# FFN gate and up projections by Strassen's seven products in a hybrid decoder step

## The diff under test

The first turn of each layer stays as it was. From the second turn on, gate and up are computed by Strassen's scheme with seven products in place of eight: the contraction (1024) is cut into two halves of four blocks of 128, the 256 features into two blocks of 128, and the tokens into quarters of 258, of which two (0 and 2, or 1 and 3) make one half. A product is 4 contraction blocks by 2 quarters by 3 passes, 24 matmuls of 258 columns. VectorE forms the four sums of weight blocks per matrix (in the raw weights), and once a layer the sums of token halves (`t1`, `t2`, `t3`, and one more that replaces a part of `hH` and `hL`, made on GpSimd). Weights are cut into high and low in pieces of 128x512 in a ring of six, 18 pieces a turn (7 for gate, 7 for up, 4 for down). Two banks hold one product; ScalarE copies a bank pair to SBUF (`kept`), and VectorE adds it to another pair (`outputs`), applies the norm's factor (`scaled`) and multiplies gate by up. The down projection goes by quarters of 258 tokens through eight banks, except in the last turn, which goes by thirds as before. In the diff, blank lines are left out.

```diff
+TURNS = FG - 1
+W_FFN = (UNITS, UNITS + 3 * TURNS)
+ALL_UNITS = UNITS + 6 * TURNS
+RING = 6
+QT = T // 4
+A_PIECES, A_PRODS, A_DOWN = 18, 14, 32
+PIECE_SOURCE = (0, 1, 2, 0, 3, 1, 4)
+BANK_A, BANK_B, BANK_E = (0, 6), 2, 4
+DOWN_BANKS = (0, 1, 4, 5, 2, 3, 6, 7)
+DOWN_QUARTERS = (0, 2, 1, 3)
...
+    def halves(h, r, c_):
+        return h[:, 4 * r:4 * r + 4, :].rearrange("p k (b c n) -> p c k b n", b=2, c=2)[:, c_]
+    def columns_of(h, f, c_):
+        return h[:, f, :].rearrange("p (b c n) -> p c b n", b=2, c=2)[:, c_]
+    def pair(b):
+        return ps[:, b:b + 2, 0:QT]
+    def a_source(m, piece):
+        k = PIECE_SOURCE[piece % 7]
+        return aS[:, :] if k == 4 else raw[m][:, k * 4 * P:(k + 1) * 4 * P]
...
+            def turn_loads(i, n, last=False):
+                pool.wait_ge(a_ready, AU + turns(i, n, A_PIECES, 7))
+                turn_load(i, n, 2)
+                if last:
+                    return
+                pool.wait_ge(a_ready, AU + turns(i, n, A_PIECES, 14))
+                turn_load(i + 1, n, 1)
+                pool.wait_ge(a_ready, AU + turns(i, n, A_PIECES, 18))
+                turn_load(i + 1, n, 0)
+            def ffn_loads(n, u0):
+                first_loads(n, u0)
+                with pool.Fori(1, TURNS) as i:
+                    turn_loads(i, n)
+                turn_loads(TURNS, n, True)
...
+            def piece_hi(i, n, q):
+                unit = min(q // 7, 2)
+                if unit == 2:
+                    act.wait_ge(a_loaded[0], turns(i, n, 32, 32))
+                    source = raw[0][:, (q - 14) * 4 * P:(q - 13) * 4 * P]
+                else:
+                    source = a_source(unit, q)
+                    if q % 7 in (0, 1, 4):
+                        act.wait_ge(a_loaded[unit], turns(i, n, 16 * (2 - unit), 16))
+                    else:
+                        act.wait_ge(s_step, AU + turns(i, n, 8, 4 * unit + {2: 2, 3: 3, 5: 4, 6: 1}[q % 7]))
+                act.activation(pH[q % RING][:, :], source, ACT.Copy).then_inc(a_hi, 1)
+            def ring_free(i, n, q, j0):
+                if q >= RING:
+                    act.wait_ge(prod_done, AU + turns(i, n, A_PRODS, q - RING + 1))
+                elif j0 is not None:
+                    act.wait_ge(job_done, j0 + (12 if q < 2 else FFN_J))
+                elif q < 2:
+                    act.wait_ge(prod_done, AU + turns(i, n, A_PRODS, q - 1))
+                else:
+                    act.wait_ge(down_done, 4 * AU + downs(i, n, 0))
+            def cut_pieces(i, n, qs, j0=None):
+                for q in qs:
+                    ring_free(i, n, q, j0)
+                    piece_hi(i, n, q)
+            def kept(i, n, unit, k):
+                bank = (BANK_A[unit], BANK_E, BANK_A[unit], BANK_B)[k]
+                act.wait_ge(prod_done, AU + turns(i, n, A_PRODS, 7 * unit + (1, 3, 4, 6)[k]))
+                act.wait_ge(c_done, AU + turns(i, n, 8, 4 * unit + (-1, 0, 1, 2)[k]))
+                act.activation((aE if k == 1 else aX)[:, :, :], pair(bank), ACT.Copy).then_inc(e_kept, 1)
+            def gate(i, n, k):
+                act.wait_ge(c_scaled, 2 * AU + turns(i, n, 8, k + 1))
+                g = columns_of(hG, k % 2, k // 2)
+                act.activation(g, g, ACT.Silu).then_inc(g_silu, 1)
+            def hidden_hi(i, n, k):
+                act.wait_ge(u_prod, 2 * AU + turns(i, n, 4, k + 1))
+                act.activation(columns_of(hidH, k % 2, k // 2), columns_of(hG, k % 2, k // 2), ACT.Copy).then_inc(w_hi, 1)
...
+            def ffn_turn(i, n, j0=None, last=False):
+                cut_pieces(i, n, range(2, 6), j0)
+                if j0 is not None:
+                    t_cut(n, 3, t1H[:, :, :, :], t1[:, :, :, :])
+                kept(i, n, 0, 0)
+                cut_pieces(i, n, range(6, 8))
+                kept(i, n, 0, 1)
+                cut_pieces(i, n, range(8, 9))
+                gate(i, n, 0)
+                kept(i, n, 0, 2)
+                cut_pieces(i, n, range(9, 11))
+                gate(i, n, 1)
+                kept(i, n, 0, 3)
+                cut_pieces(i, n, range(11, 13))
+                gate(i, n, 2)
+                gate(i, n, 3)
+                kept(i, n, 1, 0)
+                cut_pieces(i, n, range(13, 15))
+                hidden_hi(i, n, 0)
+                kept(i, n, 1, 1)
+                cut_pieces(i, n, range(15, 16))
+                kept(i, n, 1, 2)
+                cut_pieces(i, n, range(16, 18))
+                kept(i, n, 1, 3)
+                for k in range(1, 4):
+                    hidden_hi(i, n, k)
                 if not last:
-                    cut_hi(u0 + 3, j0 + 12, i, 3, FFN_J)
-                    cut_hi(u0 + 4, j0 + 12, i, 3, FFN_J)
-            ffn_turn(0, J_FFN0, U_FFN0, 1)
-            with act.Fori(1, FG) as i:
-                ffn_turn(i, J_FFN0, U_FFN0)
+                    cut_pieces(i + 1, n, range(2))
...
+            def token_parts(m, kc, b):
+                c_ = b if m in (0, 1) else None
+                if m in (2, 3, 6):
+                    return [x_[:, kc, b, :] for x_ in {2: (t3H, t3L), 3: (t2H, t2L), 6: (t1H, t1L)}[m]]
+                row, q = {0: (0, 2 * b), 1: (4, 2 * b), 4: (0, 2 * b + 1), 5: (4, 2 * b + 1)}[m]
+                return [x_[:, row + kc, quarter(q)] for x_ in (hH, hL)]
+            def product(i, n, unit, m):
+                q = 7 * unit + m
+                pe.wait_ge(a_ready, AU + turns(i, n, A_PIECES, q + 1))
+                bank = BANK_B if m in (1, 5) else BANK_E if m in (2, 4) else BANK_A[unit]
+                for b in range(2):
+                    for kc in range(4):
+                        h_, l_ = token_parts(m, kc, b)
+                        a_, r_ = [x_[q % RING][:, kc * P:(kc + 1) * P] for x_ in (pH, pL)]
+                        for y_, (lhs, rhs) in enumerate(((a_, h_), (a_, l_), (r_, h_))):
+                            mm = pe.matmul(pair(bank)[:, b, :], lhs, rhs, start=(m in (0, 1, 2, 5) and kc == 0 and y_ == 0),
+                                           stop=(kc == 3 and y_ == 2), skip_group_check=True)
+                mm.then_inc(prod_done, 1)
+            def ffn_turn(i, n, j0=None, last=None, n_next=None):
+                if j0 is not None:
+                    for b in range(NB):
+                        pe.wait_ge(drained[(j0 + b) % NB], drain(j0 + FFN_J - NB + b))
+                for unit in range(2):
+                    if unit == 0 and j0 is None:
+                        pe.wait_ge(down_drained, 4 * AU + downs(i, n, -6))
+                    if unit == 1 and j0 is None:
+                        pe.wait_ge(down_drained, 4 * AU + downs(i, n, 0))
+                    product(i, n, unit, 0)
+                    if unit == 0 and j0 is None:
+                        pe.wait_ge(down_drained, 4 * AU + downs(i, n, -2))
+                    if unit == 1:
+                        pe.wait_ge(e_kept, AU + turns(i, n, 8, 4))
+                    product(i, n, unit, 1)
+                    if j0 is not None and unit == 0:
+                        pe.wait_ge(t_ready, STOOD + 4 * n + 1)
+                    if unit == 1:
+                        pe.wait_ge(c_done, AU + turns(i, n, 8, 2))
+                    product(i, n, unit, 2)
+                    if j0 is not None and unit == 0:
+                        pe.wait_ge(t_ready, STOOD + 4 * n + 2)
+                    pe.wait_ge(e_kept, AU + turns(i, n, 8, 4 * unit + 1))
+                    product(i, n, unit, 3)
+                    if j0 is not None and unit == 0:
+                        pe.wait_ge(t_ready, STOOD + 4 * n + 3)
+                    pe.wait_ge(e_kept, AU + turns(i, n, 8, 4 * unit + 2))
+                    product(i, n, unit, 4)
+                    pe.wait_ge(c_done, AU + turns(i, n, 8, 4 * unit + 1))
+                    product(i, n, unit, 5)
+                    if j0 is not None and unit == 0:
+                        pe.wait_ge(t_ready, STOOD + 4 * n + 4)
+                    pe.wait_ge(e_kept, AU + turns(i, n, 8, 4 * unit + 3))
+                    product(i, n, unit, 6)
+                pe.wait_ge(a_ready, AU + turns(i, n, A_PIECES, 18))
+                pe.wait_ge(c_done, AU + turns(i, n, 8, 6))
+                pe.wait_ge(e_kept, AU + turns(i, n, 8, 8))
+                if last is not None:
+                    for x, t in enumerate(T_ORDER):
+                        for d in range(KC):
+                            if x == 0 and d == 0:
+                                pe.wait_ge(c_done, AU + turns(i, n, 8, 8))
+                                pe.wait_ge(w_ready, 2 * AU + turns(i, n, 4, 4))
+                            j = last + x * KC + d
+                            s = (14 + d // 2) % RING
+                            wv = [[x_[s][:, k * 2 * P + d % 2 * P:k * 2 * P + d % 2 * P + P] for x_ in (pH, pL)] for k in range(2)]
+                            passes(ps[:, bank_free(j), 0:TS], wv, [[x_[:, k, tok(t)] for x_ in (hidH, hidL)] for k in range(2)])\
```

(254 more changed lines are left out.)

195 lines of the change are left out of this document (115 added, 80 removed).

## The program it belongs to

```python
def swiglu(h, w_gate, w_up, w_down):
    return (jax.nn.silu(h @ w_gate) * (h @ w_up)) @ w_down

for i in range(DEPTH):                       # DEPTH = 2
    hp = rmsnorm(xp, mix_norm[i])
    hs = rmsnorm(xs, mix_norm[i])
    ...                                      # mixer A (attention) or B (retention) for prompt and samples
    xp = xp + yp
    xs = xs + ys
    xp = xp + swiglu(rmsnorm(xp, ffn_norm[i]), f_w_gate[i], f_w_up[i], f_w_down[i])
    xs = xs + swiglu(rmsnorm(xs, ffn_norm[i]), f_w_gate[i], f_w_up[i], f_w_down[i])
```

## Baseline

| what | value |
|---|---|
| median of 3 runs | 3174.03 us (3172.45 to 3177.16) |
| profiled execution, span | 3174.5 us |
| TensorE matmul busy | 3091.1 us (97%) |
| VectorE busy | 1573.0 us (50%) |
| ScalarE busy | 871.7 us (27%) |
| GpSimd busy | 202.8 us (6%) |
| TensorE's share of the chain that ended last | 87% |
| mean granted TensorE clock | 0.991 of full speed |

### Its profile

The page is one execution under the profiler, slowest core; times in us unless marked ns, Lnnn a source line. Parts: engine busy times, 40 slices in busy tenths (PEclk is TensorE's granted clock), DMA queues, the critical chain, the costliest instruction groups (busy, mean ns, idle before and its releaser), DMA issues.

```text
span 3174.5 us, 51614 instructions
## 1 busy us (share of the span) xinstructions
PE 3091.1 (97%) x20426; PEld 2890.9 (91%) x20426; DVE 1573.0 (50%) x3331; ACT 871.7 (27%) x2230; POOL 202.8 (6%) x271
## 2 busy tenths in 40 slices
PE   9999999689999999999999999999999999999999
PEld 7877878669999999999899998888889999999999
DVE  6574737557444454448131322366766454444454
ACT  6343436643111111114222121433444111111110
POOL 0000001012000000003000000011112000000000
PEclk9999999989999999999999999999999999999999
DMA  6222256567111111111313232567661111111111
GB/s 232 92 91 101 74 182 194 159 255 275 61 40 40 40 57 49 53 40 41 116 59 128 83 101 96 181 218 227 207 219 54 40 53 53 53 40 40 40 40 53
DMA packets 152985, 331.18 MB, mean 104 GB/s; under 512 B 18736, under 2 KB 72144, under 8 KB 136904
## 3 DMA queue, kind: packets, MB, share of 16 engines
q1 hardware_dynamic: 134984, 200.20, 18.9%
q0 software_dynamic: 17856, 128.98, 11.8%
HBM read 255.16 MB, written 101.76 MB: 112 GB/s over the span
## 4 chain that ended last, share of the span: by engine, by line
PE 87%; DVE 4%; DMA 4%; SPq 2%; ACT 2%; issue 1%; DVEq 0%; ACTq 0%
PE ps L1065 64%; PE ps L1087 17%; PE ps L1205 1%; DMA ret_s<-zS 1%; DMA chunk<-g_cols 1%; PE ps L1078 1%; PE ps L1388 1%; PE ps L1166 1%; DMA cb<-acc_rows 1%; PE ps L1184 1%; SPq L508 1%; PE ps L1383 0%; ACT sc L839 0%; DVE sc L1554 0%; DVE hL L1443 0%
## 5 line engine op out<-in xcount | busy, mean ns | idle before, releaser
L1065 PE MATMUL ps<-hH,wH 128*128 128x344 f32 x2880 | 921.0, 320 | 2.8 <-issue 2.1
L1065 PE MATMUL ps<-hH,wL 128*128 128x344 f32 x2880 | 919.0, 319 | 0.0
L1065 PE MATMUL ps<-hL,wH 128*128 128x344 f32 x2880 | 918.3, 319 | 0.0
L1065 PEld LDWEIGHTS ps<-hH,wH 128*128 128x128 f32 x2880 | 541.8, 188 | 4.9 <-issue 3.5
L1065 PEld LDWEIGHTS ps<-hH,wL 128*128 128x128 f32 x2880 | 541.0, 188 | 0.0
L1065 PEld LDWEIGHTS ps<-hL,wH 128*128 128x128 f32 x2880 | 540.0, 187 | 0.7
L1437 DVE TENSOR_TENSOR wL<-raw,wH 128x2048 fp32r<-128x2048 f32 x121 | 278.7, 2303 | 337.3 <-ACT wH L740 337.1
L740 ACT ACTIVATE wH<-raw 128x2048 fp32r<-128x2048 f32 x122 | 231.2, 1910 | 745.2 <-PE ps L1065 661.0
L1065 PE MATMUL ps<-hidH,wH 128*128 128x344 f32 x1056 | 339.1, 321 | 0.0
L1065 PE MATMUL ps<-hidH,wL 128*128 128x344 f32 x1056 | 338.2, 320 | 0.0
L1065 PE MATMUL ps<-hidL,wH 128*128 128x344 f32 x1056 | 338.1, 320 | 0.0
(11 more groups left out here) (199 smaller groups left out, 3689.1 us busy)
## 6 DMA issues: line engine op xcount, KB each, us to landing
raw<-in_w POOLq DMA_DIRECT2D x122, 1024.0 KB, 5.2
qkv_rows<-ot SPq DMA_DIRECT2D x72, 256.0 KB, 2.0
zS<-in_state_in SPq DMA_DIRECT2D x32, 512.0 KB, 4.6
ret_s<-zS SPq DMA_DIRECT2D x32, 512.0 KB, 5.4
kv_s<-in_cache SPq DMA_DIRECT2D x2, 8160.0 KB
qkv<-qkv_rows SPq DMA_DIRECT2D x48, 256.0 KB, 4.1
g_cols<-rw SPq DMA_DIRECT2D x48, 172.0 KB, 2.8
v_rows<-rw SPq DMA_DIRECT2D x32, 256.0 KB, 2.1
```

The lines of the kernel that those rows point to most:

```text
L1065: mm = pe.matmul(out, lhs[k][a], rhs[k][b], start=(k == 0 and q == 0), stop=(k == n - 1 and q == 2))
```

## A guess before measuring

The prediction took TensorE to bound the kernel where the change acts: 3174 us, less 90 over 20 turns, plus 14 (8 of new TensorE waits and 3 for each layer's first turn), made 3098 us, range 3072 to 3160.

## Timing with the edit

The edit saved 1.7% of the run time.

The changed kernel took 3122.49 us (median, 3116.67 to 3123.85) against 3173.95 us before: 51.5 us less, a ratio of 0.9833, 95% interval [0.9819, 0.9847]. The forecast was 3098 us, range 3072 to 3160.

A forecast was written before the change was run, and what follows sets the result against it.

The forecast's parts named there:

- The price of a matmul of 258 columns: In the 20 changed turns: 120 ns each, so 528 cost 63.4 us, 4.5 us less a turn, 90 us in all.
- the bound for a load: For TensorE's weight loads: at most 119 ns each, from 23 matmuls of 64 columns with own loads in 2.73 us.
- The rival: In the turns: a matmul costs 128 ns, saving nothing; VectorE adds 1.5 us of waits each; 3200 us; slower had 0.15.
- Steady turns: In the 20 turns: VectorE, busy about 48 of 63 us, adds 0.4 us of TensorE waits each, 8 us.
- the sum: Whole kernel: 3174 us before, less 90 for cheaper turns, plus 14 for waits and first turns, gives 3098 us.
- each layer's first turn: In the first turn of each layer: the extra token sums cost 3 us.
- same: Whole kernel: the outcome of an unchanged time, chance 0.04, beside faster 0.81 and slower 0.15.

## Afterwards

### Why the forecast was right, and what it missed

The kernel is faster because TensorE, which bounds it, has an eighth less of gate and up to compute: seven products in place of eight. With one product in each seven run twice, so eight as in the plain scheme, the kernel took 3239.75 us, 117 us more than the changed one and 2% more than before; by the price of the matmuls it is 20 turns x 48 matmuls x 0.1199 us = 115 us. Dropping the eighth product is the whole gain; quarters, ring and further work on VectorE together only cost.

The price of a matmul of 258 columns was forecast as 120 ns, as the point where a stream nearly proportional to columns (157 ns at 344, 0.23 us at 512) meets weight loads of at most 119 ns. It is 119.9 ns: 4169 matmuls in 500 us of steady turns. The number was right; that the two meet there was not. The run of 23 matmuls of 64 columns, which gave the bound for a load, took 2.73 us, and its first seven took 0.94 us in the kernel before:
```profile
499.82 0.94 PE L1205 MATMUL ps<-qkv,pt 128*128 128x64 f32 x7
```
So the sixteen between lie 0.112 us apart, below 119.9, while the straight line through the two wider widths gives 120. By these rows it is the columns that set the price. The rival, that weight load and stream hinder each other so that one costs 128 ns and nothing is saved, did not come. The Trainium skill, "TensorE: Matmul & The Clock Gate", section Back-to-back issue gap, gives columns / 2.4 GHz + 2.5 ns at full clock for matmuls issued by themselves, an estimate of 110 ns for 258 columns, and says that in a stream of weight loads and matmuls both set the distance. The trace has 9% more than the formula, and the measurement decides.

Steady turns were forecast with 0.4 us of waits each, 8 us in all, because VectorE would be busy 48 of 63 us. It is busy 350 of 500 us, 44 of 63, and TensorE is busy 500 of 500: these waits are none. The bare matmuls are worth 67.9 - 528 x 0.1199 = 4.6 us a turn, 93 us over the 20 with the last turns counted by themselves (336 x 0.1199 + 144 x 0.157). Measured were 51.5 us, so some 41 us went, where the sum had allowed 14.

The term that was mis-sized is each layer's first turn, put at 3 us for the token sums; it cost some 15. The 144 matmuls of its down projection, 22.6 us at 157 ns, took 38 us. Ten operations of 2064 elements, 2.3 us each at best, stand in VectorE's queue there between those that free TensorE's banks; VectorE is busy 36.8 of the 38 us, and TensorE waits 20.9 us for its adds in the two layers. About half of this comes from GpSimd, which made one of the sums beside them: while it ran, a VectorE operation took 5.71 us in place of 2.30, another 3.47 in place of 0.69. With GpSimd's part nearly taken out the waits for the adds in the down projection fell from 19.3 to 9.7 us and the kernel took 3110.81 us, 11.7 less; with all token sums nearly taken out it took 3092.67 us, 29.8 less, 14.9 a layer. Most of the shortfall is here.

A second term was not in the sum at all: the last turn of a layer takes its down projection by thirds, and the first (tokens 344 to 687) holds parts of quarters from both halves, so it can't start when half of the hidden values is there, as the other turns do; TensorE waits 5.4 us in each layer for the last hidden values. With that down projection fed from other data and not waiting, the kernel took 3115.60 us, 6.9 less. The second layer's wait was gone; the first layer's moved a few jobs on, since VectorE cuts weights for the next stage ahead of its adds. With both places freed the kernel took 3085.38 us, 4 us above the sum of the matmuls, with one wait of 5.6 us left.

The waits cost more than their length. In the profiled execution the two FFNs, from the first turn's down projection to the end of the last, took 1358.9 us against 1406.4 before, 47.5 less, so 45 short of the 93 (41 by the medians of whole executions, whose other stages vary too); the waits are 31.7 us of it. Behind them the records show a granted clock at the lower level, 1.2 GHz: in the 6 us behind the last turn's wait, at a mean of 0.59 of full speed, 24 matmuls of 344 columns took 250 ns each, against 157 at full clock. Over the first turns' down projections and the last turns the means are 0.96, 0.82, 0.95 and 0.98 in 38, 38, 72 and 71 us, an estimate of 13 us lost at most. That this makes up the rest was worked out from such rows, not tested by itself.

So the direction and the price of a matmul were foreseen, the losses were not: the time fell into the range because its upper end left 62 us above the forecast. If "same" means within 2%, a gain of 1.7% is that case, and the forecast had given it a chance of 0.04 only.

### What to carry to other kernels

Where TensorE is busy throughout, a turn is priced by its matmuls times the start-to-start distance at the new width; here a straight line through two wider widths gave it. Then price the seams apart from the steady turns: a prologue that puts long operations into the queue of the engine that frees the banks, and an epilogue that leaves the new order for the old one, took some 41 of 93 us here. A sum moved to GpSimd was not free for VectorE where both read two operands from SBUF.

### What the runs showed of the hardware

VectorE and GpSimd did not run these operations side by side: VectorE's operation that makes the low part of the third token sum (`t3L`) took 5.71 us beside GpSimd operations of 4.23 and 5.78 us, and 2.29 with these nearly taken out. The ends read as if the one had shut out the other: this operation ended 2.16 us after GpSimd's first, about its own length, and a weight sum that takes 0.69 us alone ended 0.55 us after GpSimd's second. The adds between them, which read one operand from PSUM, took 0.93 us for two, as they do without GpSimd. This is what the Trainium skill, "SBUF — State Buffer", section Who interferes with whom, says: a VectorE instruction with two SBUF inputs contends with a GpSimd instruction that reads SBUF, one with at most one such input does not, outside VectorE's two-port modes; the trace agrees on both.
